# Key-side projections of a decoder layer, chunk by chunk of the depth into five open PSUM banks in place of matrix by matrix

## The chip, the cores and the metric

One Trainium2 chip, eight cores, one launch. Each core computes 64 of the 512 tokens and all cores run the same program on their own data. The metric is the device time of the slowest core in microseconds (us). The kernel before takes 336.79 us (median of three runs, 335.75 to 343.13). Two changes of this kernel can be told apart when they differ by about 2%, or 6.7 us.

## The reference, cut to what matters

The layer is: an RMS norm of x, one input projection, attention, an output projection with a residual, a second RMS norm, and a product-key expert layer that gathers 128 rows of `u` and `v` for every token; then a last norm.

```python
a = rms_norm(h, ln1_g[l])                     # (512, 1024)
proj = a @ w_in[l]                            # 1024 deep
q_n, kc, vc, kss, vss, kw, vw, gt, q_s, k_s, v_s = jnp.split(proj, split_idx, axis=-1)
o_n = nsa_attention(q_n, kc, vc, kss, vss, kw, vw, gt, ...)   # compressed, selected, window
o_s = swa_attention(q_s, k_s, v_s, sinks, slopes)             # 128 token window
h = h + concat([o_n, o_s]) @ w_out[l]
h = h + peer_ffn(rms_norm(h, ln2_g[l]), ...)  # uc = u[eidx]; vc = v[eidx]
```

The case is about five of the products of `a @ w_in`: kc, vc, kss, kw (128 columns each, all 512 tokens) and k_s (64 columns, used twice side by side, the last 256 tokens). Each has a depth of 1024, which is eight chunks of 128.

## The kernel before, in words

Everything is float32 in memory. The projections run on TensorE in its one-pass float32 format (fp32r), so each operand is split in two: a high part, written by ScalarE as a rounded copy, and a low part, which VectorE computes as the operand minus its high part. A product is then three matmuls: high by high, x low by weight high, x high by weight low. The norm's gain is multiplied in with the split of x; the norm's factor per token (rstd) comes in later, when the results leave PSUM, so the projections need not wait for it.

The stage that the change touches, from the start of the program:

- **SyncE** (`load`, L275) issues all large transfers on one queue in the order written: half of the kc weights, the small constants, x's chunk 0, the other half of kc, x's chunks 1 to 7, the vc matrix, the ks matrix (into the tile `t_n`), the core's own constants, the value weights, then after a wait on `k_low` the kw and the k_s matrices, the eight chunks of the query weights `w_q`, the tables. Behind waits come the hidden weights `w1` (two halves, the second after `rstd_spread`), `w2`, keys, the output weights and the expert query weights. In the trace x's chunks are the source `in_xT`; they land in region `r`.
- **ScalarE** makes `k_hi` of kc in two halves (L645) and `x_hi` chunk by chunk (L649), then `k_hi` of vc and ks (`split_k`, L615), the squares of x (L621), `k_hi` of kw, `v_hi` (L656), `k_hi` of k_s.
- **VectorE** makes `k_lo` and `x_lo` in the same order (L1045, L1048, L844), adds up the squares (L1059), makes `v_lo` (L1065).
- **TensorE** runs twelve warm-up matmuls on zeros (L423), then `project_k` for one matrix after the other: kc, vc, ks, then the sums of the squares over the partitions (L429 for the own tokens, L432 for all), then kw and k_s. `project_k` of kc follows x as it arrives (high product L340, then the two low products of the chunk before, L348 and L349); the other matrices run all eight high products first, then the sixteen low ones. Each matrix has a bank of its own (`K_BANK`). The weights lie in a ring of two matrices, and the semaphore `projected` counts matrices.
- **The rstd chain**: L432 on TensorE, then `ms` on VectorE (L1063), a power of minus one half on GpSimd (L790), `diag_r` on VectorE (L1068), and TensorE's L438, which spreads rstd over all partitions. Then `project_v` of the four token blocks, the queries (L454), hidden layer and attention, the output product (L415), and the expert layer, whose gathers are issued by GpSimd (L813) and consumed by VectorE (L1024) and TensorE (L603).

A matmul with 512 moving columns is written 128x512; the k_s matrix has 256 moving columns. In float32 the trace counts two instructions for one matmul; an fp32r matmul is one.

Of the kernel before, what the change touches and what calls it, by code (L numbers as in the profile page):

```python
# [17 lines left out]
ACT = mybir.ActivationFunctionType  # L18
# [6 lines left out]
P = 128  # L25
# [33 lines left out]
RAW_SLOT = {KC: 0, VC: 1, KS: 2, KW: 1, KSW: 0}  # L59
# [35 lines left out]
def program(nc, w, out):  # L95
# [100 lines left out]
    k_raw = [k_landed[:, 0], k_landed[:, 1], t_n[:, :, :].rearrange("p s (k c) -> p (s k) c", c=P)]  # L196
# [73 lines left out]
    with ctx, nc.Block() as block:  # L270

        @block.sync
        def _(sp):
# [35 lines left out]
            sp.wait_ge(S["projected"], 5)  # L309
# [16 lines left out]
        def _(pe):  # L326
            def project_k(n):

                width = SWA_KEYS if n == KSW else SEQ
                cols = slice(SEQ - width, SEQ)  # L330
                dst = ps[:, K_BANK[n], 0:width]
                behind = 1 if n == KC else KD
                if n > KC:
                    pe.wait_ge(S["k_high"], n)
                for k in range(KD + behind):
# [6 lines left out]
                    if b == 0 and n > KC:  # L342
                        pe.wait_ge(S["k_low"], n)
# [874 lines left out]
```

## Time and profile before

| | us |
|---|---|
| median of three runs | 336.79 |
| range of the three | 335.75 to 343.13 |
| the profiled execution's own time | 338.8 |
| its span, slowest core (core 3) | 337.0 |
| spans of the eight cores | 330.3 to 337.0 |
| TensorE busy, core 3 | 221.8 (66%) |
| VectorE busy | 173.1 (51%) |
| ScalarE busy | 94.2 (28%) |
| GpSimd busy | 94.9 (28%) |

The profile is of one execution, and its rows are of core 3 unless a group names another core. PE is TensorE's matmul unit, PEld its weight load, DVE is VectorE, ACT ScalarE, POOL GpSimd, SPq SyncE's queue. The granted clock (PEclk) is 1.00 at 2.4 GHz and 0.50 at 1.2 GHz. Ends of matmuls are modelled and overlap the next one, so the time that a matmul takes in a row of equal ones is the distance from one start to the next. A span begins with the first instruction; 338.8 less 337.0 is the 1.8 us around it.

### The profile page before, as it was taken

The numbers are of one execution on the slowest core, as the hardware profiler recorded it, in microseconds if no ns is written. First come the engines' busy times: TensorE is split into PE (matmuls) and PEld (weight loads), VectorE is DVE, ScalarE is ACT, GpSimd is POOL, SyncE is SP. The second block draws the span as 40 slices with busy tenths as digits, with TensorE's granted clock in tenths as the row PEclk, the third lists the DMA queues.
The fourth block names the chain that finished last, engine by engine and source line by source line (L and its number), as shares of the span: only waits on it lengthen the run. The fifth ranks groups of instructions, "written<-read, shape, count | busy, mean of one in ns | idle before, by whom it ended". The sixth has DMA issues, their size and how long they took to land.

```text
span 337.0 us, 3132 instructions; the slowest of 8 cores (330.3 to 337.0 us)
## 1 busy us (share of the span) xinstructions
PE 221.8 (66%) x1000; PEld 109.6 (33%) x1000; DVE 173.1 (51%) x483; ACT 94.2 (28%) x224; POOL 94.9 (28%) x90
## 2 busy tenths in 40 slices
PE   5899999999999853741845609444508446546571
PEld 4678896465764632310201102001002011011020
DVE  1785360147722481188843787344697344444611
ACT  3665061167550300311315102115102124121210
POOL 0102335012000173040573313633405233626000
PEclk9698998899999995895797556858567655755656
DMA  6999998999940089999699999999999999999940
GB/s 180 304 321 319 353 335 311 323 277 319 340 158 0 2 252 308 343 332 340 212 296 334 346 337 340 339 339 343 341 344 332 324 334 341 340 335 339 307 178 31
DMA packets 15280, 97.32 MB, mean 289 GB/s; under 512 B 1696, under 2 KB 2208, under 8 KB 6432
## 3 DMA queue, kind: packets, MB, share of 16 engines
q0 software_dynamic: 9792, 67.11, 59.5%
q1 hardware_dynamic: 5472, 30.01, 27.8%
q8 instruction: 8, 0.13, 0.1%
q14 instruction: 8, 0.07, 0.1%
HBM read 96.85 MB, written 0.26 MB: 288 GB/s over the span
## 4 chain that ended last, share of the span: by engine, by line
PE 37%; DMA 31%; DVE 11%; issue 8%; ACT 4%; POOL 4%; another core or an unknown queue 3%; SPq 0%; POOLq 0%; DVEq 0%
DMA wo<-in_uv,expert 22%; DMA v_rows<-in_uv,expert 6%; PE ps L603 5%; DVE vals L1024 4%; PE ps L348 3%; PE ps L340 3%; PE ps L349 3%; PE ps L398 3%; PE ps L569 3%; PE ps L454 3%; PE ps L368 2%; PE ps L415 2%; DMA r<-in_xT 2%; POOL v_rows L813 2%
## 5 line engine op out<-in xcount | busy, mean ns | idle before, releaser
L603 PE MATMUL ps<-v_rows,rstd_b 128*64 128x512 f32 x140 | 54.3, 920 | 48.8 <-ACT rstd_b L754 44.7
L603 PE MATMUL ps<-wo,rstd_b 128*64 128x512 f32 x116 | 43.8, 888 | 40.4 <-ACT rstd_b L754 40.4
L1024 DVE CUSTOM_DVE_ANT_0 vals<-v_rows,r 128x1024 f32<-128x1024 f32 x35 | 42.9, 1225 | 33.4 <-DMA v_rows<-in_uv,expert 32.3
L813 POOL DMA_INDIRECT v_rows<-in_uv,expert x32 | 37.7, 1179 | 48.6 <-PE ps L603 44.9
L1024 DVE CUSTOM_DVE_ANT_0 vals<-wo,r 128x1024 f32<-128x1024 f32 x29 | 35.5, 1225 | 26.4 <-DMA wo<-in_uv,expert 24.2
L813 POOL DMA_INDIRECT wo<-in_uv,expert x28 | 30.5, 1090 | 62.4 <-PE ps L603 55.6
L748 ACT ACTIVATE act_out<-act_in,stat 128x2 f32<-128x2 f32 x32 | 9.5, 295 | 134.3 <-DVE act_in L1024 134.3
L603 PEld LDWEIGHTS ps<-v_rows,rstd_b 128*64 128x64 f32 x140 | 12.4, 190 | 88.3 <-ACT rstd_b L754 67.0
L603 PEld LDWEIGHTS ps<-wo,rstd_b 128*64 128x64 f32 x116 | 9.9, 188 | 74.8 <-ACT rstd_b L754 60.9
L754 ACT ACTIVATE rstd_b<-tabs,wgt 128x64 f32<-128x64 f32 x64 | 18.8, 340 | 9.6 <-DVE wgt L1036 9.6
L569 PE MATMUL ps<-r 128*64 128x256 f32 x128 | 16.4, 414 | 0.3 <-DVE r L1111 0.3
L348 PE MATMUL ps<-x_lo,k_hi 128*128 128x512 f32 (+1 forms) x40 | 16.1, 409 | 0.0
L349 PE MATMUL ps<-x_hi,k_lo 128*128 128x512 f32 (+1 forms) x40 | 15.8, 403 | 0.0
L766 POOL TENSOR_TENSOR stat<-stat,half 128x1 f32<-128x1 f32 x3 | 1.7, 553 | 48.0 <-DVE stat L867 48.0
L340 PE MATMUL ps<-x_hi,k_hi 128*128 128x512 f32 (+1 forms) x40 | 12.2, 421 | 4.3 <-ACT x_hi L649 4.3
L1036 DVE SCALAR_TENSOR_TENSOR wgt<-act_out,rgsum,gate 128x2 f32<-128x2 f32 x32 | 7.1, 222 | 12.8 <-ACT act_out L748 12.8
L569 PEld LDWEIGHTS ps<-r 128*64 128x64 f32 x128 | 10.3, 151 | 5.2 <-issue 2.2
L398 PE MATMUL ps<-v_rows,vals 128*128 128x128 f32 (+1 forms) x80 | 10.7, 276 | 0.0
L340 PEld LDWEIGHTS ps<-x_hi,k_hi 128*128 128x128 f32 x40 | 8.1, 216 | 6.5 <-ACT x_hi L649 5.0
L398 PEld LDWEIGHTS ps<-v_rows,vals 128*128 128x128 f32 (+1 forms) x80 | 9.5, 181 | 1.7 <-issue 1.6
L358 PE MATMUL ps<-v_hi,x_hi 128*128 128x256 f32 (+2 forms) x32 | 10.1, 316 | 0.0
L627 ACT ACTIVATE r<-r,nmin 128x512 f32<-128x512 f32 (+1 forms) x12 | 7.8, 649 | 8.1 <-DVE nmin L881 7.9
(183 smaller groups left out, 338.3 us busy)
## 6 DMA issues: line engine op xcount, KB each, us to landing
r<-in_wq SPq DMA_DIRECT2D x4, 2048.0 KB, 19.0
r<-in_w_q SPq DMA_DIRECT2D x8, 512.0 KB, 12.5
r<-in_w SPq DMA_DIRECT2D x2, 2048.0 KB, 17.2
wo<-in_w_out SPq DMA_DIRECT2D x1, 4096.0 KB, 15.9
r<-in_xT SPq DMA_DIRECT2D x8, 256.0 KB, 7.6
k_raw<-in_w_k SPq DMA_DIRECT2D x3, 512.0 KB, 7.4
r<-in_w_v SPq DMA_DIRECT2D x1, 1376.0 KB, 14.8
keys<-in_keys SPq DMA_DIRECT2D x1, 1024.0 KB, 15.0
```

What stands on the lines that cost most here:

```text
L340: pe.matmul(dst, k_hi[:, n % 2, k, :], x_hi[:, k, cols], start=(k == 0), stop=False)
L348: pe.matmul(dst, k_hi[:, n % 2, b, :], x_lo[:, b, cols], start=False, stop=False)
L349: mm = pe.matmul(dst, k_lo[:, n % 2, b, :], x_hi[:, b, cols], start=False, stop=(b == KD - 1))
L358: pe.matmul(dst, x_hi[:, k, ts], v_hi[:, k, 0:width], start=(k == 0), stop=False)
L398: mm = pe.matmul(out_ps(n), vals[:, TT - chunks + c, cols], probsT[:, n % 2, c, :], start=(c == 0 and (n == 0 or kind == 0)), stop=(n == P ...
L454: mm = pe.matmul(ps[g * OWN:(g + 1) * OWN, Q_BANK, :], x_own[:, k, :], w_q[:, k, g * HALF:(g + 1) * HALF], start=(k == 0), stop=(k == KD - 1))
L569: mm = pe.matmul(ps[hp * OWN:(hp + 1) * OWN, PQ_BANK, 0:256], hT[:, b, g * OWN:(g + 1) * OWN], wq[i][:, k, hp * 256:(hp + 1) * 256], start ...
L603: mm = pe.matmul(ps[g * OWN:(g + 1) * OWN, MIX_BANK, :], spread[:, n % 4, :], v_part(n)[:, g * HALF:(g + 1) * HALF], start=False, stop=(n ...
L748: act.activation(act_out[:, cols], act_in[:, cols], ACT.Gelu_apprx_tanh, scale=stat[:, 6:7]).then_inc(S["geluded"], 1)
L754: act.activation(spread[:, n % 4, :], diag2, ACT.Copy, scale=wgt[:, n:n + 1]).then_inc(S["spread_set"], 1)
L813: pool.indirect_dma_start(rows, None, table, bass.IndirectOffsetOnAxis(ap=at, axis=0)).then_inc(got, 16)
L1024: dve.tensor_tensor_reduce(products, u_part(n), h_rep, 1.0, 0.0, ALU.mult, ALU.add, act_in[:, n:n + 1]).then_inc(S["dotted"], 1)
```

## The change

Loads, splits and products of the five key-side matrices go by chunk of the depth. The weights are laid out in memory as eight chunks of 128 x 640 (five kinds of 128 columns). SyncE issues weight chunk k and x chunk k in turns, with no wait in between; eight raw places hold all chunks (three in `k_raw`, four in `r`, one in `t_n`). ScalarE and VectorE split chunk k of the weights and chunk k of x one behind the other into a ring of three chunks. TensorE's `project_k(k)` runs 15 matmuls into five banks that stay open until the last chunk; `projected` counts chunks. The sums of the squares stand between chunks 6 and 7. The squares and their additions go between the splits of chunks 4 to 7. `v_lo` goes ahead of `ms` on VectorE. On GpSimd the clearing of `v_rows` 4 goes behind the additions to `blocks` and waits for `v_made`.

```diff
-RAW_SLOT = {KC: 0, VC: 1, KS: 2, KW: 1, KSW: 0}
+KINDS = 5
+K_RING = 3
...
+            for k in range(KD):
+                load(k_raw[k], w["w_k"][k].rearrange("p (n c) -> p n c", n=KINDS), k_in[k])
+                if k == 0:
+                    load(small[:, :], w["small"], small_in)
                 load(xT[:, k, :], w["xT"][k], xT_in[k])
-            load_k(VC)
-            load_k(KS)
             load(own[:, :], w["own"], own_in)
             load(v_raw, w["w_v"].rearrange("p (k c) -> p k c", k=KD), v_in)
-            sp.wait_ge(S["k_low"], VC)
-            load_k(KW)
-            load_k(KSW)
...
+            def project_k(k):
+
+                def products(weights, x, start, stop):
+                    for n in range(KINDS):
+                        width = SWA_KEYS if n == KSW else SEQ
+                        mm = pe.matmul(ps[:, K_BANK[n], 0:width], weights[:, k % K_RING, n, :], x[:, k, SEQ - width:],
+                                       start=start, stop=stop)
+                    return mm
+
+                pe.wait_ge(S["k_high"], k + 1)
+                pe.wait_ge(S["x_high"], k + 1)
+                products(k_hi, x_hi, k == 0, False)
+                pe.wait_ge(S["k_low"], k + 1)
+                products(k_lo, x_hi, False, False)
+                pe.wait_ge(S["x_low"], k + 1)
+                products(k_hi, x_lo, False, k == KD - 1).then_inc(S["projected"], 1)
...
-            for n in (KC, VC, KS):
-                project_k(n)
+            for k in range(KD - 1):
+                project_k(k)
...
             mm.then_inc(S["squares_summed"], 1)
-            project_k(KW)
-            project_k(KSW)
+            project_k(KD - 1)
...
+            def split(k):
+                act.wait_ge(k_in[k], 16)
+                if k >= K_RING:
+                    act.wait_ge(S["projected"], k - K_RING + 1)
+                act.copy(k_hi[:, k % K_RING], k_raw[k]).then_inc(S["k_high"], 1)
+                if k == 0:
+                    act.wait_ge(small_in, 16)
+                act.wait_ge(xT_in[k], 16)
+                act.activation(x_hi[:, k, :], xT[:, k, :], ACT.Copy, scale=gain1[:, k:k + 1]).then_inc(S["x_high"], 1)
...
             for k in range(KD):
...
+                split(k)
+                if k == 4:
+                    square(0)
+                    square(1)
+                if k == 5:
+                    square(2)
+                    square(3)
+                if k == 6:
+                    for kk in range(4, KD):
+                        square(kk)
             act.wait_ge(v_in, 16)
             act.copy(v_hi[:, :, :], v_raw).then_inc(S["v_high"], 1)
...
+            dve.wait_ge(S["v_high"], 1)
+            dve.tensor_tensor(v_lo[:, :, :], v_raw, v_hi[:, :, :].bitcast(F32), ALU.subtract).then_inc(S["v_low"], 1)
             dve.wait_ge(S["squares_summed"], 1)
             dve.tensor_scalar(ms[:, :], ps[:, SPREAD_BANK, 0:TT], 1.0 / D, EPS, ALU.mult, ALU.add).then_inc(S["mean_kept"], 1)
-            dve.wait_ge(S["v_high"], 1)
-            dve.tensor_tensor(v_lo[:, :, :], v_raw, v_hi[:, :, :].bitcast(F32), ALU.subtract).then_inc(S["v_low"], 1)
-            split_low(KSW)
```

TensorE, kernel before, around the sums of the squares (`own,r` is the square sum by ones; the rows ahead of it are the last of the ks matrix, those behind it the kw matrix, and then comes k_s with 256 columns):

```order
L348 MATMUL ps<-x_lo,k_hi 128x512
L349 MATMUL ps<-x_hi,k_lo 128x512
L429 MATMUL ps<-stat,own 128x1
L432 MATMUL ps<-own,r 128x1 x4
L340 MATMUL ps<-x_hi,k_hi 128x512 x8
```

TensorE, changed kernel, the same place (chunk 6's last rows, the sums, chunk 7 whole, and L419, which is L438 of before):

```order
L322 MATMUL ps<-x_lo,k_hi 128x512 x4
L322 MATMUL ps<-x_lo,k_hi 128x256
L411 MATMUL ps<-stat,own 128x1
L414 MATMUL ps<-own,r 128x1 x4
L322 MATMUL ps<-x_hi,k_hi 128x512 x4
L322 MATMUL ps<-x_hi,k_hi 128x256
L322 MATMUL ps<-x_hi,k_lo 128x512 x4
L322 MATMUL ps<-x_hi,k_lo 128x256
L322 MATMUL ps<-x_lo,k_hi 128x512 x4
L322 MATMUL ps<-x_lo,k_hi 128x256
L419 MATMUL ps<-r,own 128x512
```

Before, 72 of the 120 key-side matmuls stand ahead of the sums and 48 behind them (24 of 512 and 24 of 256 columns); after the change 105 stand ahead and 15 behind (12 and 3).

ScalarE, kernel before, from the end of the x splits to the copy of rstd (`r<-r` is a square):

```order
L615 CAST k_hi<-k_raw 128x1024
L615 CAST k_hi<-t_n 128x1024
L621 ACTIVATE r<-r 128x512 x8
L615 CAST k_hi<-k_raw 128x1024
L656 CAST v_hi<-r 128x2752
L615 CAST k_hi<-k_raw 128x1024
L659 COPY rstd_b<-ps 128x512
```

ScalarE, changed kernel, from the split of chunk 6:

```order
L596 CAST k_hi<-r 128x640
L600 ACTIVATE x_hi<-r,small 128x512
L607 ACTIVATE r<-r 128x512 x4
L596 CAST k_hi<-t_n 128x640
L600 ACTIVATE x_hi<-r,small 128x512
L639 CAST v_hi<-r 128x2752
L641 COPY rstd_b<-ps 128x512
```

The last four squares now stand between two splits of chunks, and `v_hi` stands behind the last split.

## Rows read from the trace of the kernel before

**Rows 1.** Timeline of GpSimd and chain of waits, expert stage: start us, us, what.
```profile
117.19 1.17 POOL L813 DMA_INDIRECT wo<-in_uv,expert  x1 [3.48 <-DVE expert L987]
...
216.72 21.08 DMA v_rows<-in_uv,expert
```
**Rows 2.** Timeline at the start, ScalarE and GpSimd: start, duration, [idle before <- releaser].
```profile
7.68 0.72 ACT L649 ACTIVATE x_hi<-r,small 128x512 fp32r<-128x512 f32 x1 [2.40 <-DMA r<-in_xT]
...
15.03 1.04 POOL L786 TENSOR_TENSOR x_own<-r,small 128x512 f32<-128x512 f32 x1 [14.20 <-DMA r<-in_xT]
```
**Rows 3.** Timeline of TensorE, from the warm-ups to the spread of rstd.
```profile
1.05 4.39 PE L423 MATMUL ps<-vals 128*128 128x128 f32 x24 [1.05 <-DVE vals L1039]
8.45 0.79 PE L340 MATMUL ps<-x_hi,k_hi 128*128 128x512 f32 x1 [3.02 <-ACT x_hi L649]
10.56 0.79 PE L340 MATMUL ps<-x_hi,k_hi 128*128 128x512 f32 x1 [1.32 <-ACT x_hi L649]
...
13.29 0.63 PE L340 MATMUL ps<-x_hi,k_hi 128*128 128x512 f32 x1
13.72 0.63 PE L348 MATMUL ps<-x_lo,k_hi 128*128 128x512 f32 x1
...
17.90 2.01 PE L340 MATMUL ps<-x_hi,k_hi 128*128 128x512 f32 x8
...
23.29 0.43 PE L349 MATMUL ps<-x_hi,k_lo 128*128 128x512 f32 x1
23.55 2.27 PE L340 MATMUL ps<-x_hi,k_hi 128*128 128x512 f32 x8
...
29.85 0.31 PE L429 MATMUL ps<-stat,own 128*128 128x1 f32 x2
...
37.49 1.11 PE L340 MATMUL ps<-x_hi,k_hi 128*128 128x256 f32 x8
...
40.35 1.02 PE L438 MATMUL ps<-r,own 128*128 128x512 f32 x2
```
**Rows 4.** Windows of core 3: busy us of each engine, granted clock, DMA share, GB/s.
```profile
6.00:8.00 2.00, 0.00 (x0) 0.00 (x0) 0.69 (x1) 0.32 (x1) 0.00 (x0) 0.88 0.98 301
...
14.00:16.00 2.00, 2.00 (x9) 1.62 (x9) 1.01 (x1) 1.38 (x2) 0.97 (x1) 0.91 0.97 322
...
24.00:36.00 12.00, 12.00 (x52) 10.20 (x52) 8.50 (x9) 5.98 (x6) 4.11 (x2) 0.81 0.99 327
```
**Rows 5.** Timeline of TensorE on core 0, and one of its windows.
```profile
7.40 0.50 PE L340 MATMUL ps<-x_hi,k_hi 128*128 128x512 f32 x1 [1.13 <-ACT x_hi L649]
10.21 0.79 PE L340 MATMUL ps<-x_hi,k_hi 128*128 128x512 f32 x1 [2.30 <-ACT x_hi L649]
...
16.00:18.00 2.00, 2.00 (x10) 1.67 (x9) 1.23 (x1) 0.29 (x1) 0.00 (x0) 0.98 1.08 354
```
**Rows 6.** Timeline of the rstd chain, VectorE and GpSimd.
```profile
31.27 0.16 DVE L1063 TENSOR_SCALAR ms<-ps 128x4 f32<-128x4 f32 x1 [3.14 <-PE ps L432]
31.35 3.02 DVE L1065 TENSOR_TENSOR v_lo<-r,v_hi 128x2752 fp32r<-128x2752 f32 x1
...
31.58 3.68 POOL L790 TENSOR_TENSOR rstd<-ms,half 128x4 f32<-128x4 f32 x1 [15.51 <-DVE ms L1063]
...
35.42 0.68 DVE L1068 TENSOR_TENSOR r<-small,rstd 128x512 f32<-128x512 f32 x1
```
**Rows 7.** Timeline of ScalarE and VectorE, splits and squares.
```profile
14.24 1.38 ACT L649 ACTIVATE x_hi<-r,small 128x512 fp32r<-128x512 f32 x2 [1.13 <-DMA r<-in_xT]
16.19 1.05 ACT L615 CAST k_hi<-k_raw 128x1024 fp32r<-128x1024 f32 x1 [0.57 <-DMA k_raw<-in_w_k]
...
25.30 0.64 ACT L621 ACTIVATE r<-r 128x512 f32<-128x512 f32 x1 [0.16 <-DVE r L1059]
...
26.78 2.48 ACT L656 CAST v_hi<-r 128x2752 fp32r<-128x2752 f32 x1
...
17.28 1.22 DVE L844 TENSOR_TENSOR k_lo<-k_raw,k_hi 128x1024 fp32r<-128x1024 f32 x1
```

More of the change, by code:

```diff
@@ L195, in program @@
     probsT = v_rows[:, 5, :].rearrange("p (s c q) -> p s c q", s=2, c=TT)
-    k_raw = [k_landed[:, 0], k_landed[:, 1], t_n[:, :, :].rearrange("p s (k c) -> p (s k) c", c=P)]
+    k_raw = [k_landed[:, k] for k in range(3)] + [part(r1, KD * SEQ + D + SEQ + i * KINDS * P, KINDS * P) for i in range(4)]
+    k_raw += [t_n[:, :, :].rearrange("p s c -> p (s c)")[:, 0:KINDS * P]]
+    k_raw = [a.rearrange("p (n c) -> p n c", n=KINDS) for a in k_raw]
     slots = [wo[:, 2 * i:2 * i + 2, :].rearrange("p k c -> p (k c)") for i in range(4)]
@@ L326, in _ @@
         def _(pe):
[L327 to L335, printed above, removed]
-                    if k < KD:
-                        if n == KC:
-                            pe.wait_ge(S["x_high"], k + 1)
-                            pe.wait_ge(S["kc_high"], k // (KD // 2) + 1)
-                        pe.matmul(dst, k_hi[:, n % 2, k, :], x_hi[:, k, cols], start=(k == 0), stop=False)
-                    b = k - behind
-                    if b == 0 and n > KC:
-                        pe.wait_ge(S["k_low"], n)
-                    if b >= 0:
-                        if n == KC:
-                            pe.wait_ge(S["x_low"], b + 1)
-                            pe.wait_ge(S["kc_low"], b // (KD // 2) + 1)
-                        pe.matmul(dst, k_hi[:, n % 2, b, :], x_lo[:, b, cols], start=False, stop=False)
-                        mm = pe.matmul(dst, k_lo[:, n % 2, b, :], x_hi[:, b, cols], start=False, stop=(b == KD - 1))
-                mm.then_inc(S["projected"], 1)
+            def project_k(k):
[12 more added lines that the diff above has]
+                products(k_hi, x_lo, False, k == KD - 1).then_inc(S["projected"], 1)
             def project_v(t):
@@ L798, in _ @@
             pool.wait_ge(tabs_in, 16)
-            pool.wait_ge(S["k_low"], KS)
+            pool.wait_ge(S["v_made"], TT)
+            pool.memset(v_rows[:, 4, :], 0.0).then_inc(S["qT_cleared"], 1)
             window_distances(0)
@@ L1061, in _ @@
-            split_low(KW)
+                if k == KD - 1:
+                    dve.wait_ge(own_in, 16)
+                    own_step.add(dve.tensor_scalar(nsink[:, :], sink, -1.0, None, ALU.mult))
+                    mean_square(0, xo, rstd_b[:, :], S["own_squared"])
+                split_low(k)
+                if k == 4:
+                    add_square(1)
+                if k == 5:
+                    add_square(2)
+                    add_square(3)
+                if k == 6:
+                    for kk in range(4, KD):
+                        add_square(kk)
@@ L1174, in layouts @@
                                    first(ln2_g).reshape(2, PAIRS, P).transpose(2, 1, 0).reshape(P, KD)] + pe, 1)),
-        "w_k": c(np.stack([chunked(a) for a in (kc, vc, ks, kw, np.concatenate([k_s, k_s], 1))])),
+        "w_k": c(np.concatenate([kc, vc, ks, kw, k_s, k_s], 1).reshape(KD, P, KINDS * P)),
         "w_q": c(np.concatenate(queries, 1).reshape(KD, P, D)),
```

87 lines of the change are left out of this document (23 added, 64 removed).

## The prediction

> **What bounds the kernel now.** I read the chain of waits first, then TensorE's timeline at the start, then the windows for its clock, then the engines that feed it. The last two thirds are the expert stage: the first gather is issued at 117.19 us and the chain then runs through gathers [rows 1]. Nothing there is changed, so what the first stage gains or loses moves the first gather, and the end with it. In the first stage TensorE is the bound: after 10.56 us it hardly rests until the spread of rstd, L438, at 40.35 [rows 3]. What this change is worth is therefore how far L438 moves.
>
> Three things make up those 40 us. **A thin start:** x's chunk 0 is there at 7.68 [rows 2], one matmul runs at 8.45, the next only at 10.56, since it needs x's chunk 1 [rows 3]. **A low clock:** the warm-ups end at 5.44, the granted clock falls within the window 6 to 8 (0.88) and is back at 1.00 only in the window 14 to 16 (0.91, so at about 14.3) [rows 4]. A 512-column matmul takes 0.43 us then (13.29 to 13.72) and 0.23 later ((2.01 - 0.39) / 7 in the row of eight at 17.90) [rows 3]. **A reduced clock:** 0.81 from 24 to 36 [rows 4], where one takes 0.263 (23.29 to 23.55) [rows 3]. It begins near 22.3.
>
> The rstd chain is hidden: `ms` at 31.27, the power from 31.58 to 35.26, `diag_r` from 35.42 to 36.10 [rows 6], so 4.8 us from `ms` to a possible L438, and TensorE comes 4.25 us later, at 40.35, because kw and k_s stand in between.
>
> **The change part by part.** The key-side work is the same: 96 matmuls of 512 columns and 24 of 256. One of 256 columns takes (1.11 - 0.28) / 7 = 0.12 us at full clock [rows 3], about 0.52 of a wide one. So a chunk is 12 + 3 x 0.52 = 13.6 units, the seven chunks ahead of the sums 94.9, a unit being 0.43, 0.227 or 0.263 us.
>
> *Start.* Ahead of x's chunk 0 now lie 320 + 88 + 256 = 664 KB instead of 600. From chunk 0 (600 KB, 7.68) to the last x chunk (2648 KB, 15.03) [rows 2] the queue landed 280 KB per us, so the start is 0.2 us later: 8.65. Each further chunk pair is 576 KB, 2.06 us, less than the 3.1 us that TensorE takes for it at full clock; chunk 7 is there at 22.3. Descriptors of 2560 bytes stand between the 2048 and the 4096 of before, so I cost them at nothing. The wait of SyncE on `k_low` goes; nothing on TensorE waited for what was behind it.
>
> *No hole behind the first matmul.* Chunk 0 gives 15 matmuls where kc gave one. TensorE runs through from 8.65 instead of 10.56. This is the whole gain. On core 3 the clock rose 3.7 us after 10.56, on core 0 about 5.8 us after 10.21 (0.98 in the window 16 to 18) [rows 5]. So the low stretch ends between 12.4 and 14.4 now; I take 13.4.
>
> *Banks and waits.* Taking five banks in turns is not shown for this product; where the bank changed from one matrix to the next the distance stayed 0.26 us (23.29 to 23.55) [rows 3], and the low product of 13.72 waited for a semaphore of its own at no cost, so I take zero for banks and waits. The bound above is a stop of 0.16 us at each chunk, which is what ScalarE's square at 25.30 lost to its wait for VectorE [rows 7]: 8 x 0.16 = 1.3 us, 1.1 of it ahead of the sums. Below it is zero, since no matmul gets shorter.
>
> *End of chunk 6.* By 13.4: 4.75 / 0.427 = 11.1 units. By 22.25: 8.85 / 0.227 = 39.0 more. The other 44.8 take 0.263 each: 11.8 us, end at 34.0 (33.5 with the early rise, 34.5 with the late one). From L429 (29.85) [rows 3] to `ms` (31.27) [rows 6] are 1.42 us: **`ms` at 35.4**, 4.1 us later than before, since 105 matmuls now stand ahead of the sums and not 72.
>
> *The rstd chain comes out.* `ms` at 35.4 plus 4.8 is **L438 at 40.2** (39.7 to 40.7). Chunk 7 takes 12 x 0.263 + 3 x 0.14 = 3.6 us, from 35.3 to 38.9, so TensorE then stands still for 1.3 us. Without that wait the gain would be 1.45 us; with it 0.15 is left on a core like core 3. A stall goes and another wait is late next.
>
> *Is something later than the sums?* ScalarE's split of chunk k waits for chunk k - 3. A split of 640 columns costs ScalarE about 0.7 (between 0.62 for 512 and 1.05 for 1024) plus 0.69 for x [rows 7], so 1.4 us against 3.1 or more on TensorE. Chunk 3 ends at 23.3; split 6 to 24.7; four squares at 0.64 + 0.16 [rows 7] to 27.9; split 7 to 29.3; `v_hi` 2.48 [rows 7] to 31.8; `v_lo` 3.02 [rows 6] to 34.8. That is 0.6 us ahead of `ms`, which stands behind it on VectorE: cost zero, but with little cover. Each 0.6 us by which TensorE were faster would then be lost in this queue. The own tokens' mean square and VectorE's last split (0.8 + 0.7) fit in ScalarE's `v_hi`.
>
> *Downstream.* On GpSimd the clearing for `qT` (0.95 us in the trace) now waits for `v_made`, near 54.7, and its readers run ten us later; the first half of `w1` is issued near 30 instead of 26, with the query weights still queued. Both zero.
>
> *Other cores.* On core 0 the first matmul ran at 7.40 in 0.50 us, so still at full clock; the clock fell in the hole of 2.3 us behind it [rows 5]. If TensorE starts at 7.6 there and never rests, the clock may never fall. Then 14.65 / 0.227 = 64.5 units are done by 22.25, the other 30.4 end at 30.2, split 6 waits for its data (20.3) and the queue above gives `v_lo` at 31.8: L438 at 36.7 instead of 40.7 on that core, 4 us earlier. Such cores were about half of the eight. The metric is the slowest, and core 3, the slowest here, is of the other kind; but which core is slowest changes once some are 4 us ahead. I put the mean gain of the slowest at 0.8 us, between 0.15 and 4.
>
> **Against the trace, by the Trainium skill.** The windows show 0.81 from 24 to 36 on this core [rows 4]. The Trainium skill, "TensorE: Matmul & The Clock Gate", section "Seeing it yourself", says that once three cores of a die run dense matmuls a peak-current limit takes the die to 13/16 of the clock and holds it while the load lasts. That speaks against the change: a denser start would bring the limit sooner, and chunk 7 with its 512-column matmuls would keep it up to the spread. By it the sum would lose some tenths of a us more; by the rows alone the reduced stretch starts at 22.3 as before.
>
> **The sum.** The profiled execution took 338.8 us; less 0.8 is 338.0. It lay 2.0 above the median, so the forecast for the median is 336.79 - 0.8 = **336.0 us**. A difference of 2% (6.7 us) is about what can be told from no change.
>
> **Rivals.**
> 1. *The clock stays up on the slowest core too.* For it: core 0's first matmul at full clock [rows 5]. Against it: on core 3 the clock was already down before x's chunk 0 arrived [rows 4], and this change doesn't bring that chunk sooner. Gain 3.6 to 4: 333.0 us. Chance 0.18.
> 2. *Slower: the new wait ahead of L438 lets the clock fall.* TensorE rests for 1.3 us just before the value projections; if the clock drops there, they start at 1.2 GHz. A low stretch lasts 3.7 to 5.8 us [rows 3, 5] at half the rate, so it costs 1.9 to 2.9 us: L438's gain of 0.15 is gone and the result is about 338.8 us on the slowest core. It decides if TensorE's rest ahead of L438 is long enough to bring the clock down; after the warm-ups, which ended at 5.44, the window 6 to 8 still shows 0.88, so the clock outlasted a rest of more than 1.3 us there [rows 3, 4], which speaks against it. Chance 0.15.
> 3. *The reduced clock comes sooner and stays longer.* If it starts 1.9 us earlier, 8.4 units cost 0.036 more each, 0.3 us; if it also covers the value projections (13 us at full clock, times 0.16) 2 us. Result 336.3 to 338.3, say 337.3. Chance 0.12.
> 4. *The rstd chain is not exposed,* since the cores' TensorE is slower for another reason: then L438 follows chunk 7 and the gain is up to 1.45: 335.3. Chance 0.05.
>
> **How the numbers follow.** The forecast has 0.50, the rivals 0.18, 0.15, 0.12 and 0.05. The forecast's own range is 335.0 to 337.5. The range for 8 in 10 reaches to rivals 1 and 2, and takes in the spread of the medians: 332.8 to 339.3. Faster by over 2% would need more than the whole start to vanish: 0.03. Slower by over 2% needs rivals 2 and 3 together with a bank cost: 0.04. Within 2%: 0.93.
>
> **What would show it.** In the changed profile: the first key-side matmul near 8.7 and no hole behind it (right) or a hole at chunk 1 (the load rate is wrong). `squares_summed` near 35 and `ms` 4 us later than before. An idle time of about 1.3 us ahead of L419, released by VectorE's `diag_r`. If TensorE has no wait there, the exposed chain was wrong. If `ms` comes late with the sums long done, it was `v_lo`. If the cores split in two groups by L419's start, 4 us apart, the clock stayed up on some. If the first gather moves by more than L419, something downstream that I cost at nothing has a price.

## The result, and the profile after

The changed kernel takes 334.05 us (median of 41 runs, 331.8 to 337.53), the kernel before, run beside it, 337.54 (41 runs, 335.17 to 344.54). The ratio is 0.9901 [0.9885, 0.9916], so 3.3 us less; the forecast was 0.8 less. Executions in which a die showed a lower clock and took 1 to 5% longer are left out of every ratio; they were half of those of the changed kernel in r_after and r_after3 and one in eleven of the kernel before's, which nothing here explains, and e2, e2b, e4 and e6 have no ratio since one execution of each was left.

The slowest core of the profiled execution (334.34 us) is again core 3. First the head of its page, then TensorE's timeline from the warm-ups to the query projections (start, duration, what, [idle before it <- releaser]).

```profile
span 332.5 us, 3136 instructions; the slowest of 8 cores (327.2 to 332.5 us)
```

```profile
1.05 5.49 PE L405 MATMUL ps<-vals 128*128 128x128 f32 x24 [1.05 <-DVE vals L1029]
7.06 1.28 PE L322 MATMUL ps<-x_hi,k_hi 128*128 128x512 f32 x5 [0.52 <-ACT x_hi L600]
8.17 1.21 PE L322 MATMUL ps<-x_hi,k_lo 128*128 128x512 f32 x5
9.22 1.21 PE L322 MATMUL ps<-x_lo,k_hi 128*128 128x512 f32 x5
...
13.39 1.21 PE L322 MATMUL ps<-x_hi,k_hi 128*128 128x512 f32 x5
...
16.68 1.36 PE L322 MATMUL ps<-x_hi,k_hi 128*128 128x512 f32 x5
...
30.89 0.31 PE L411 MATMUL ps<-stat,own 128*128 128x1 f32 x2
31.06 1.21 PE L414 MATMUL ps<-own,r 128*128 128x1 f32 x8
...
34.48 1.20 PE L322 MATMUL ps<-x_lo,k_hi 128*128 128x512 f32 x5
35.51 1.02 PE L419 MATMUL ps<-r,own 128*128 128x512 f32 x2
```

Beside [rows 3], four things are new. The first key-side matmul runs at 7.06, not 8.45. No idle time stands in any later row: 15 matmuls per chunk follow one another, where the kernel before had one and then a hole until 10.56. The row of 13.39 has a next start 1.04 us later, as that of 8.17, so TensorE runs at the full rate from the first chunk on; nothing ran at 0.43 us. From 16.68 the distance is 1.18 for the same five, the reduced clock. And the spread of rstd, L419 (L438 before), runs at 35.51, not 40.35, and with no idle time ahead of it.

The windows of the same core (busy us of each engine with counts, granted clock, DMA share, GB/s) show both clocks.

```profile
6.00:14.00 8.00, 7.48 (x36) 6.08 (x36) 4.83 (x7) 5.08 (x7) 0.00 (x0) 1.00 1.00 317
14.00:16.00 2.00, 2.00 (x11) 1.67 (x10) 0.66 (x2) 0.78 (x2) 0.00 (x0) 0.93 0.98 331
16.00:32.00 16.00, 16.00 (x74) 13.76 (x72) 14.75 (x19) 11.20 (x16) 1.12 (x1) 0.81 1.01 328
32.00:34.00 2.00, 2.00 (x11) 1.74 (x11) 0.64 (x3) 0.00 (x0) 1.03 (x1) 0.86 0.97 313
```

Before, the window 6 to 8 had 0.88 and 14 to 16 still 0.91 on the way up [rows 4]; now it is 1.00 until 14. The reduced clock of 0.81 comes near 15, where it came near 22.3. Seven of the eight cores keep the clock at the start. Core 6, whose first key-side matmul comes last (8.60), doesn't, as its windows show.

```profile
8.00:10.00 2.00, 1.41 (x4) 1.15 (x5) 1.47 (x2) 1.90 (x4) 0.00 (x0) 0.67 1.01 343
10.00:12.00 2.00, 2.00 (x7) 1.61 (x6) 2.00 (x4) 1.26 (x2) 0.00 (x0) 0.50 1.01 284
12.00:14.00 2.00, 2.00 (x11) 1.70 (x10) 0.17 (x1) 0.37 (x1) 0.00 (x0) 0.98 1.04 334
```

The rstd chain, VectorE and GpSimd of core 3, answers to [rows 6]:

```profile
29.14 3.03 DVE L1046 TENSOR_TENSOR v_lo<-r,v_hi 128x2752 fp32r<-128x2752 f32 x1 [0.52 <-ACT v_hi L639]
32.31 0.16 DVE L1048 TENSOR_SCALAR ms<-ps 128x4 f32<-128x4 f32 x1
32.61 1.03 POOL L772 TENSOR_TENSOR rstd<-ms,half 128x4 f32<-128x4 f32 x1 [10.56 <-DVE ms L1048]
33.68 0.69 DVE L1050 TENSOR_TENSOR r<-small,rstd 128x512 f32<-128x512 f32 x1 [1.21 <-POOL rstd L772]
```

`ms` is 1.0 us later than before (32.31 against 31.27). The power, the same instruction on the same 128 x 4 values, takes 1.03 us and not 3.68, and on VectorE nothing stands between `ms` and `diag_r` (L1050). So `diag_r` is done at 34.37, 2.1 us behind `ms`, and not 4.8. In the kernel before two instructions stood between them: `v_lo`, and behind it the split of k_s, which `diag_r` (35.42, [rows 6]) followed with no idle time.

```profile
34.28 1.22 DVE L844 TENSOR_TENSOR k_lo<-k_raw,k_hi 128x1024 fp32r<-128x1024 f32 x1
```

Behind L419 nothing changed: from it to the first gather are 76.64 us now (112.15) and were 76.84 (117.19, [rows 1]).

```profile
112.15 1.17 POOL L795 DMA_INDIRECT wo<-in_uv,expert  x1 [3.47 <-DVE expert L977]
```

Over the eight cores the mean start of the spread went from 40.24 to 36.24 and that of the first gather from 116.16 to 112.70, 3.5 us, which is what the time shows.

### The profile page after: what moved, and what is told of

The parts are those of the page before. It is cut to its first block, busy times and chain, and to the rows that moved or that the text cites. A ratio compares the mean times of both kernels' runs of the same rounds, so it can differ in the third digit from the quotient of the medians.

```text
span 332.5 us, 3136 instructions; the slowest of 8 cores (327.2 to 332.5 us)
## 1 busy us (share of the span) xinstructions
PE 214.4 (64%) x1000; PEld 108.5 (33%) x1000; DVE 173.9 (52%) x485; ACT 94.2 (28%) x226; POOL 90.0 (27%) x90
## 3 DMA queue, kind: packets, MB, share of 16 engines
q1 hardware_dynamic: 5760, 30.01, 27.6%
## 4 chain that ended last, share of the span: by engine, by line
PE 38%; DMA 31%; DVE 11%; issue 8%; ACT 4%; another core or an unknown queue 4%; POOL 3%; SPq 0%; POOLq 0%; DVEq 0%; ACTq 0%
DMA wo<-in_uv,expert 23%; PE ps L322 8%; DMA v_rows<-in_uv,expert 6%; PE ps L584 5%; DVE vals L1014 4%; PE ps L350 3%; PE ps L380 3%; PE ps L550 3%; PE ps L442 3%; POOL v_rows L795 2%; PE ps L435 2%; PE ps L397 2%; PE ps L359 2%; DMA r<-in_xT 1%
## 5 line engine op out<-in xcount | busy, mean ns | idle before, releaser
L584 PE MATMUL ps<-v_rows,rstd_b 128*64 128x512 f32 x140 | 52.4, 887 | 53.4 <-ACT rstd_b L736 50.5
L584 PE MATMUL ps<-wo,rstd_b 128*64 128x512 f32 x116 | 39.3, 804 | 42.3 <-ACT rstd_b L736 42.3
L795 POOL DMA_INDIRECT v_rows<-in_uv,expert x32 | 35.7, 1114 | 53.3 <-PE ps L584 49.4
L795 POOL DMA_INDIRECT wo<-in_uv,expert x28 | 29.1, 1038 | 63.2 <-PE ps L584 55.9
L584 PEld LDWEIGHTS ps<-v_rows,rstd_b 128*64 128x64 f32 x140 | 11.7, 182 | 90.6 <-ACT rstd_b L736 71.7
L584 PEld LDWEIGHTS ps<-wo,rstd_b 128*64 128x64 f32 x116 | 9.1, 174 | 74.0 <-ACT rstd_b L736 62.6
L322 PE MATMUL ps<-x_hi,k_hi 128*128 128x512 f32 (+1 forms) x40 | 10.6, 398 | 0.5 <-ACT x_hi L600 0.5
L322 PE MATMUL ps<-x_lo,k_hi 128*128 128x512 f32 (+1 forms) x40 | 10.4, 393 | 0.0
L322 PE MATMUL ps<-x_hi,k_lo 128*128 128x512 f32 (+1 forms) x40 | 10.3, 390 | 0.0
L341 PE MATMUL ps<-v_lo,x_hi 128*128 128x256 f32 (+2 forms) x32 | 9.5, 298 | 0.0
```

The lines of the kernel that those rows point to most:

```text
L322: mm = pe.matmul(ps[:, K_BANK[n], 0:width], weights[:, k % K_RING, n, :], x[:, k, SEQ - width:], start=start, stop=stop)
L341: pe.matmul(dst, x_hi[:, k, ts], v_lo[:, k, 0:width], start=False, stop=False)
L584: mm = pe.matmul(ps[g * OWN:(g + 1) * OWN, MIX_BANK, :], spread[:, n % 4, :], v_part(n)[:, g * HALF:(g + 1) * HALF], start=False, stop=(n ...
L795: pool.indirect_dma_start(rows, None, table, bass.IndirectOffsetOnAxis(ap=at, axis=0)).then_inc(got, 16)
```

## The experiments

Three theories stood. *Work per byte:* the kernel before gets one matmul's worth of matrix (three matmuls) from each chunk of x and so waits for loads at any clock; the changed one gets fifteen from a chunk pair. *Clock:* the gain is the clock kept at the start. *Chain:* the power is short when VectorE isn't running `v_lo` beside it. The kernels ran in five groups on four chips, each beside the kernel before. One trait of the traces matters: the profiles above and the four traces of the third group (e7, e8, e9, r_after2) show the 0.81 stretch on every core; the traces of the other four groups don't show it in the first 36 us, but for two cores of e6_warm18.

**e1_fill, e1b_fill: the kernel before with its clock kept.** Six more warm-ups, and four small matmuls on zeros in the hole behind the first key-side one.

```diff
-WARM_UPS = 12
+WARM_UPS = 18
+FILLERS = 4
...
+                        if n == KC and k == 0:
+                            for _ in range(FILLERS):
+                                pe.matmul(ps[:, SPREAD_BANK, 0:P], zeros, zeros, start=True, stop=True)
```

> The kernel before with 18 warm-ups in place of 12 and 4 more matmuls on zeros behind the first key-side matmul, nothing else. Theory A (most of the gain is the granted clock, which fell in the rests of the thin start and no longer falls): the clock stays at 1.00 from the warm-ups on in most cores, 512-column matmuls take 0.23 us from 10.6 us on, L438 comes 1.5 to 2.5 us earlier than the 38.9 to 40.9 of before, and the time is 0.4 to 0.7% below before. Rival B (the gain is the work done in the hole, whatever the clock): the clock of 10 to 14 us does not matter to the end, because the reduced clock of 0.81 only starts sooner; the time is within 0.2% of before.

> The kernel before with 18 warm-ups and 4 fillers, again, beside the changed kernel on one chip. Theory A: 0.4% or more of the changed kernel's gain is here as well, ratio to before 0.994 to 0.997. Rival C (with x's chunks giving three matmuls each, TensorE is held by the loads until some 15 us at any clock): 0.997 to 1.000.

Ratios 0.9986 [0.9965, 1.0006] and 0.998 [0.9943, 1.0017]. From 8 to 30 the granted clock was 1.00 on seven of the eight cores in e1_fill and on all eight in e1b_fill; core 3 of e1_fill lost it in a hole of 2.66 us. TensorE of core 3 in e1b_fill:

```profile
7.71 0.50 PE L341 MATMUL ps<-x_hi,k_hi 128*128 128x512 f32 x1 [0.41 <-ACT x_hi L653]
8.05 1.05 PE L344 MATMUL ps<-vals 128*128 128x128 f32 x8
10.05 0.50 PE L341 MATMUL ps<-x_hi,k_hi 128*128 128x512 f32 x1 [0.94 <-ACT x_hi L653]
...
15.72 0.50 PE L352 MATMUL ps<-x_lo,k_hi 128*128 128x512 f32 x1 [0.37 <-DVE x_lo L1052]
16.06 0.40 PE L353 MATMUL ps<-x_hi,k_lo 128*128 128x512 f32 x1
16.29 2.00 PE L341 MATMUL ps<-x_hi,k_hi 128*128 128x512 f32 x8
```

At the full rate it is through with what it has and waits for the last parts of x until 15.72; the second matrix starts at 16.29. L438 comes at 37.08 on the mean of the cores, against 37.49 in the kernel before on that chip (r_before2, below). By these two traces the clock alone is worth 0.4 us in the old order (the cores of one trace lie up to 1.8 apart). Both intervals reach 1, so the times don't show even that: the clock is not the sole cause.

**e5_before_cold and e3_cold, e3b_cold: one warm-up in place of twelve,** in the kernel before and in the changed one.

```diff
-WARM_UPS = 12
+WARM_UPS = 1
```

> The kernel before with 1 warm-up matmul in place of 12. Theory A (in the kernel before the warm-ups are of no use, since the clock falls in the thin start anyway): ratio to before 0.998 to 1.002. Rival B (the warm-ups keep the clock in enough cores): 1.003 to 1.008.

> The changed kernel with 1 warm-up matmul in place of 12. Theory A (the clock that stays up is the larger part of the gain): the first key-side matmuls run at 1.2 GHz (0.43 us) for 3.5 to 6 us in every core, the spread L419 comes 1.9 to 2.9 us later than in the changed kernel less what the later start of the 0.81 stretch gives back (up to 1 us), ratio to before 0.994 to 0.998. Rival B (the gain is the filled hole and not the clock): ratio 0.990 to 0.992.

> The changed kernel with 1 warm-up matmul, again, beside the changed kernel on one chip. Theory A (most of the missed gain is the clock): 0.3 to 0.6% above the changed kernel of this group. Rival C (the gain is early work per loaded byte; a slow first chunk is mostly hidden by the wait for the second pair of chunks and, where a stretch at 0.81 exists, by its later start): 0.0 to 0.3% above it.

The kernel before doesn't notice: 1.0005 [0.9979, 1.0031]. The changed kernel with one warm-up is still faster than the kernel before: 0.9929 [0.9913, 0.9946] and, on another chip, 0.9957 [0.9928, 0.9986]. The first lies between the two forecasts for e3_cold and decides for neither. Its timeline (core 0) shows the low rate for the first 5.8 us:

```profile
6.10 2.26 PE L322 MATMUL ps<-x_hi,k_hi 128*128 128x512 f32 x5 [4.26 <-ACT x_hi L600]
8.15 2.12 PE L322 MATMUL ps<-x_hi,k_lo 128*128 128x512 f32 x5
10.07 2.01 PE L322 MATMUL ps<-x_lo,k_hi 128*128 128x512 f32 x5
11.92 1.21 PE L322 MATMUL ps<-x_hi,k_hi 128*128 128x512 f32 x5
```

**r_after, r_after3 (the changed kernel) and r_before, r_before2 (the kernel before),** for a trace of each on the chips of these groups.

> The changed kernel, unchanged, for its trace and ratio on the chip of this group. Theory A: L419 at 34 to 36 and ratio 0.988 to 0.992 on any chip, since the gain is in the first 12 us. Rival B (the gain depends on a reduced clock of 0.81 that this chip may not have): ratio outside 0.987 to 0.993.

> The kernel before, unchanged, for its trace on the chip of this group. Theory A: the granted clock falls in the rest behind the first key-side matmul on most cores and L438 comes at 38.5 to 41. Rival B: on a chip without a stretch at 0.81 it comes at 36 to 38, so that the gain has to come from somewhere else.

> The changed kernel, unchanged, as the reference of this group: ratio to before 0.988 to 0.995.

> The kernel before, unchanged, for its trace on the same chip: first key-side matmul at 7.5 to 8.0 us on average over the cores.

Changed: 0.9941 [0.9909, 0.9973] and 0.9945 [0.9901, 0.9988]. All of the following ran on one chip, means over the eight cores:

| | first key-side matmul | own sum, L429 / L411 | spread, L438 / L419 |
|---|---|---|---|
| before (r_before2) | 7.21 | 28.05 | 37.49 |
| before, clock kept (e1b_fill) | 7.76 | 27.64 | 37.08 |
| changed, one warm-up (e3b_cold) | 7.10 | 31.27 | 36.03 |
| changed (r_after3) | 7.10 | 30.14 | 34.98 |

So the change brings 1.5 us at the spread with the low clock at its start on every core, and 2.5 as it is. In r_after3 the clock fell on cores 0, 5 and 6 (0.57 to 0.61 from 8 to 12) and stayed up on five. What it is worth on a core is read from cores of the two traces that start alike: at 7.61 with the clock kept (core 3 of r_after3) the spread is at 33.99, at 7.70 and 7.80 without it (cores 4 and 7 of e3b_cold) at 36.46 and 36.53, 2.5 us; where the first matmul comes at 5.85 to 6.19, three cores in each, the means are 34.46 and 35.49, 1.0 us, of which 0.7 is there at L411 already. It is less on such a core because, with the clock kept, it rests ahead of chunk 1 (0.55 to 1.38 us); with the low clock the slower matmuls fill that time and there is no rest:

```profile
8.01 1.21 PE L322 MATMUL ps<-x_lo,k_hi 128*128 128x512 f32 x5
10.60 1.26 PE L322 MATMUL ps<-x_hi,k_hi 128*128 128x512 f32 x5 [1.38 <-ACT x_hi L600]
```

(r_after3, core 2; there is no later idle time ahead of L411.) In the old order the same clock is worth 0.4. The times don't show it in the new order either: the ratios of the changed kernel with one warm-up and with twelve overlap, 0.9957 and 0.9945 on this chip.

**e8_x_first: the changed kernel, loads in the old order.** The instructions are the same; weight chunk 0 goes first, then all of x, then weight chunks 1 to 7.

```diff
+            load(k_raw[0], w["w_k"][0].rearrange("p (n c) -> p n c", n=KINDS), k_in[0])
+            load(small[:, :], w["small"], small_in)
             for k in range(KD):
-                load(k_raw[k], w["w_k"][k].rearrange("p (n c) -> p n c", n=KINDS), k_in[k])
-                if k == 0:
-                    load(small[:, :], w["small"], small_in)
                 load(xT[:, k, :], w["xT"][k], xT_in[k])
+            for k in range(1, KD):
+                load(k_raw[k], w["w_k"][k].rearrange("p (n c) -> p n c", n=KINDS), k_in[k])
```

> The changed kernel with another order of the loads alone: weight chunk 0, the constants, all eight x chunks, then weight chunks 1 to 7. The instructions of all other engines are those of the changed kernel. Theory A (the gain is that a loaded pair of chunks gives TensorE 15 matmuls early, so work per loaded byte): chunk 1 starts near 16.5 us after a hole of 5 us or more, the spread comes at 38.5 to 42 us, and the time is 0.3 to 1.0% above before, so the whole gain is lost. Rival B (the gain is in the order on TensorE, five open banks, fewer waits): ratio to before below 0.996.

338.95 us, 1.007 [1.0035, 1.0105] of the kernel before, where the changed kernel on the same chip (r_after2) has 0.9905. The mean spread is at 42.3 instead of 36.05. TensorE of core 5:

```profile
8.49 1.20 PE L323 MATMUL ps<-x_lo,k_hi 128*128 128x512 f32 x5
15.80 2.26 PE L323 MATMUL ps<-x_hi,k_hi 128*128 128x512 f32 x5 [6.11 <-ACT x_hi L601]
17.86 2.12 PE L323 MATMUL ps<-x_hi,k_lo 128*128 128x512 f32 x5
19.78 1.35 PE L323 MATMUL ps<-x_lo,k_hi 128*128 128x512 f32 x5
```

The hole of 6.11 us is the time of seven x chunks (1792 KB at the 280 KB per us of the prediction are 6.4), and the matmuls behind it are at half rate. The banks and the instructions don't make the gain by themselves; without loads that feed TensorE 15 matmuls per pair of chunks it is lost.

**e2_vlo_behind, e2b_vlo_behind: the changed kernel with `v_lo` behind `ms`,** as the kernel before has it.

```diff
-            dve.wait_ge(S["v_high"], 1)
-            dve.tensor_tensor(v_lo[:, :, :], v_raw, v_hi[:, :, :].bitcast(F32), ALU.subtract).then_inc(S["v_low"], 1)
             dve.wait_ge(S["squares_summed"], 1)
             dve.tensor_scalar(ms[:, :], ps[:, SPREAD_BANK, 0:TT], 1.0 / D, EPS, ALU.mult, ALU.add).then_inc(S["mean_kept"], 1)
+            dve.wait_ge(S["v_high"], 1)
+            dve.tensor_tensor(v_lo[:, :, :], v_raw, v_hi[:, :, :].bitcast(F32), ALU.subtract).then_inc(S["v_low"], 1)
```

> The changed kernel with v_lo behind ms on VectorE, as it stood in the kernel before. Theory A (GpSimd's power is held up while VectorE runs v_lo beside it; with v_lo ahead it takes 1.03 us in place of 3.68): the power takes about 3.7 us again, diag_r comes 4.8 us after ms, TensorE rests 1.2 to 1.8 us ahead of the spread L419, and the time is about 0.4% above the changed kernel's, ratio to before 0.993 to 0.997. Rival B (the power is short for another reason): it stays at 1.03, TensorE has no rest, ratio 0.990 as in the changed kernel.

> The changed kernel with v_lo behind ms, again, beside the changed kernel on one chip. The power takes 3.68 us beside v_lo; TensorE rests ahead of the spread for 1.3 to 1.6 us at full clock and 0.9 to 1.4 us with a stretch at 0.81. If the exposed chain is what the prediction over-counted, the time is 0.3 to 0.45% above the changed kernel of this group; if v_lo ahead of ms costs as much as it saves (it held ms by 1 us and more on a chip without the 0.81 stretch), within 0.15%.

Each has a single run that can be compared (330.7 us both), so no ratio; the changed kernel's three on the second chip are 329.4 to 331.1, so the time shows no difference. The traces do. This is core 4 of e2b_vlo_behind, three engines:

```profile
30.48 0.16 DVE L1046 TENSOR_SCALAR ms<-ps 128x4 f32<-128x4 f32 x1 [1.14 <-PE ps L414]
30.55 3.02 DVE L1048 TENSOR_TENSOR v_lo<-r,v_hi 128x2752 fp32r<-128x2752 f32 x1
34.49 0.69 DVE L1050 TENSOR_TENSOR r<-small,rstd 128x512 f32<-128x512 f32 x1 [0.93 <-POOL rstd L772]
...
30.78 3.68 POOL L772 TENSOR_TENSOR rstd<-ms,half 128x4 f32<-128x4 f32 x1 [8.00 <-DVE ms L1046]
...
35.24 1.13 PE L419 MATMUL ps<-r,own 128*128 128x512 f32 x2 [1.58 <-DVE r L1050]
```

The 3.68 is back, and with it a rest of TensorE of 1.54 to 1.59 us ahead of L419 on every core: the wait that was forecast for the changed kernel. Two things make it. `diag_r` (L1050) now stands behind `v_lo` on VectorE, which is free for it at 33.57, where with the times of the changed kernel (1.37 us from `ms` to `diag_r`) it would have started at 31.85: 1.7 us. Then it waits for the power until 34.49: another 0.9. The mean spread is 1.1 us later than in r_after3 on the same chip (36.12 against 34.98), and so is the first gather (110.67 against 109.53), while the own sum is not (30.15 against 30.14).

That the order on VectorE counts by itself is shown by a core of the kernel before on which `v_lo` started just behind the power (r_before2, core 5):

```profile
28.90 3.02 DVE L1065 TENSOR_TENSOR v_lo<-r,v_hi 128x2752 fp32r<-128x2752 f32 x1 [0.19 <-ACT v_hi L656]
31.85 1.21 DVE L844 TENSOR_TENSOR k_lo<-k_raw,k_hi 128x1024 fp32r<-128x1024 f32 x1
32.98 0.68 DVE L1068 TENSOR_TENSOR r<-small,rstd 128x512 f32<-128x512 f32 x1
...
28.85 1.03 POOL L790 TENSOR_TENSOR rstd<-ms,half 128x4 f32<-128x4 f32 x1 [14.25 <-DVE ms L1063]
```

The power takes 1.03 here with `v_lo` beside it, and is done at 29.88, yet `diag_r` starts at 32.98, since it stands behind `v_lo` and the split of k_s. `ms` was at 28.54, so the chain is 5.1 us long with a short power.

**e4_vlo_ahead: the kernel before with `v_lo` ahead of `ms`.**

```diff
-            dve.wait_ge(S["squares_summed"], 1)
-            dve.tensor_scalar(ms[:, :], ps[:, SPREAD_BANK, 0:TT], 1.0 / D, EPS, ALU.mult, ALU.add).then_inc(S["mean_kept"], 1)
             dve.wait_ge(S["v_high"], 1)
             dve.tensor_tensor(v_lo[:, :, :], v_raw, v_hi[:, :, :].bitcast(F32), ALU.subtract).then_inc(S["v_low"], 1)
+            dve.wait_ge(S["squares_summed"], 1)
+            dve.tensor_scalar(ms[:, :], ps[:, SPREAD_BANK, 0:TT], 1.0 / D, EPS, ALU.mult, ALU.add).then_inc(S["mean_kept"], 1)
```

> The kernel before with v_lo ahead of ms on VectorE. Theory A (the power is held up by v_lo beside it): the power takes 1.0 to 2.3 us (the split of k_s may still run beside it) in place of 3.68, ms comes about 1 us later, and L438 does not move, since it waits for kw and k_s. Rival B: the power stays at 3.68.

One run can be compared, 333.5 us. Behind `ms` now stands a split of the weights, 1.22 us, and beside it the power takes 1.88 (core 2, VectorE and GpSimd):

```profile
32.08 1.22 DVE L844 TENSOR_TENSOR k_lo<-k_raw,k_hi 128x1024 fp32r<-128x1024 f32 x1
...
32.30 1.88 POOL L790 TENSOR_TENSOR rstd<-ms,half 128x4 f32<-128x4 f32 x1 [17.27 <-DVE ms L1065]
```

In both traces the power ends 0.9 us behind VectorE's instruction (34.46 and 33.57; 34.18 and 33.30). The mean spread is 37.9 against 38.2 in r_before, and TensorE has no rest ahead of L438 on any core: kw and k_s hide the chain in the old order, as the prediction had it.

**e7_split_vlo and e9_split_warm16: `v_lo` in two halves,** the second behind `diag_r`; e9 has 16 warm-ups as well.

```diff
-            dve.tensor_tensor(v_lo[:, :, :], v_raw, v_hi[:, :, :].bitcast(F32), ALU.subtract).then_inc(S["v_low"], 1)
+            dve.tensor_tensor(v_lo[:, 0:4, :], v_raw[:, 0:4, :], v_hi[:, 0:4, :].bitcast(F32), ALU.subtract).then_inc(S["v_low"], 1)
...
+            dve.tensor_tensor(v_lo[:, 4:8, :], v_raw[:, 4:8, :], v_hi[:, 4:8, :].bitcast(F32), ALU.subtract).then_inc(S["v_low"], 1)
```

> The changed kernel with v_lo in two halves: depth chunks 0 to 3 ahead of ms, chunks 4 to 7 behind diag_r; the first value projection waits for the second half at its fifth chunk. Theory A (on a chip without the 0.81 stretch ms waits for v_lo: it came 2.2 to 4.6 us behind the sums' first matmul in place of 1.3): ms follows the sums within 1.5 us of L411 in nearly all cores, the power stays at 1.03 us, the rest ahead of the spread goes, and the time is 0.2 to 0.4% below the changed kernel of this group. Rival B (the slowest core is one that started late and never waited for v_lo): within 0.1% of the changed kernel.

> The kernel of e7 with 16 warm-up matmuls in place of 12, which end near 7.0 us. Theory A (the late cores decide and lose their clock between warm-ups and first chunk): fewer cores at 1.2 GHz at 10 us, slowest spread about 1 us earlier than in e7, time 0.1 to 0.3% below e7. Rival B (a late core is late by its data, and a chunk at 1.2 GHz is then hidden by the next chunk's arrival): the same as e7 within 0.1%.

> The changed kernel, unchanged, on the chip of this group: ratio to before 0.988 to 0.995.

They were made since `v_lo` does hold `ms` up where TensorE is quick. On core 4 of r_after3, TensorE and VectorE:

```profile
28.98 1.03 PE L414 MATMUL ps<-own,r 128*128 128x1 f32 x8
...
34.83 1.13 PE L419 MATMUL ps<-r,own 128*128 128x512 f32 x2 [1.59 <-DVE r L1050]
...
29.77 3.03 DVE L1046 TENSOR_TENSOR v_lo<-r,v_hi 128x2752 fp32r<-128x2752 f32 x1 [0.62 <-ACT v_hi L639]
32.71 0.16 DVE L1048 TENSOR_SCALAR ms<-ps 128x4 f32<-128x4 f32 x1
```

The sums are done at 30.01 and `ms` starts at 32.71; TensorE rests for 1.59. Four of the eight cores of r_after3 have such a rest (0.58 to 1.59), up to 2.25 in r_after. But e7 and e9 ran on a chip with the 0.81 stretch, on which the changed kernel has no rest on any core. Beside 0.9905 [0.9876, 0.9935] of the changed kernel there, e7 has 0.9917 [0.9884, 0.995] and e9 0.99 [0.9863, 0.9936]: no difference. Whether the split is worth something where the stretch is missing was not tried.

**e6_warm18: the changed kernel with 18 warm-ups.** The diff is `WARM_UPS = 18`.

> The changed kernel with 18 warm-up matmuls in place of 12, which end near 7.6 us. Cores whose first x chunk comes late (8.4 and 8.6 us on cores 4 and 6 of the changed kernel, which ran at 1.2 GHz for a while) keep their clock; cores whose chunk comes at 5.9 start up to 1.7 us later. Theory A (the slowest core is one that lost its clock): ratio to before 0.985 to 0.989. Rival B (the slowest core is set in the gathers or starts later now): 0.989 to 0.993.

One run can be compared (329.2 us), so nothing follows.

**e10_contig: the kernel before with each half of its first weights in one piece of memory,** to see whether the layout brings the first matmul sooner.

```diff
-                load(k_raw[RAW_SLOT[KC]][:, cols], w["w_k"][KC].rearrange("p (k c) -> p k c", k=KD)[:, cols], kc_in[a])
+                load(k_raw[RAW_SLOT[KC]][:, cols], w["w_kc"][a].rearrange("p (k c) -> p k c", k=KD // 2), kc_in[a])
```

> The kernel before with the two halves of the kc weights stored each as one contiguous block of 256 KB in place of 2 KB pieces out of rows of 4 KB; instructions and order are unchanged. In the traces so far the first key-side matmul ran at 7.0 us on average in the changed kernel and at 7.7 in the one before, with more bytes ahead of it. If the layout of the first load makes that difference: first matmul at 7.0 to 7.3 on average and ratio 0.997 to 0.9995. If it is chance or the order of the loads: 7.5 to 8.0 and 0.998 to 1.002.

The mean first matmul is at 6.87, against 7.21 in r_before2 on that chip, but the time is 1.0021 [1.0, 1.0043]. Over all traces the changed kernel itself has means of 6.87 to 7.10 and the kernel before 7.21 to 7.98; what makes the difference isn't settled.

## Why the prediction was right or wrong

The time is inside the range; the gain is four times the forecast, so the case that was called likeliest is not the one that came. L419 was forecast at 40.2 and came at 35.51. On core 3 the clock takes 2.5 us off the forecast and the earlier start 1.9, the sooner reduced clock adds 1.1, and the chain behind the sums takes off 1.6 (4.6 us from L411 to L419, where 6.2 were forecast). Step by step:

*No hole behind the first matmul.* Right on core 3 and on the cores that start late; the four that start at 5.89 to 6.19 have one of 0.5 to 1.4 us ahead of chunk 1, where before every core had one, of 0.5 to 2.3 us. Without it there is no gain (e8). But it isn't the whole gain, as the prediction called it. On the chip of the table, of 2.5 us at the spread the clock is 1.05 (e3b_cold) and the place of `v_lo` 1.1 (e2b_vlo_behind); what is left, 0.3, is an estimate, as no kernel had both taken away. The other two are worth so much only in the new order: in the old one the clock brings 0.4, and the shorter chain (e4_vlo_ahead) takes away no rest of TensorE.

*Low clock until 13.4.* Wrong: rival 1, rated 0.18, came true on seven of eight cores. With the prediction's own units, 94.9 of 0.227 or 0.263 us, a kept clock moves the end of chunk 6 from 34.0 to 31.5. For core 3 the argument against it was that x's chunk 0 would come no sooner. It came sooner:

*Start at 8.65.* The first matmul ran at 7.06; that moves 31.5 to 29.6. The load rate was read as if x waited for all that lies ahead of it at 280 KB per us. Why it came sooner stays open, and it may be luck: core 3 of the kernel before had 8.81 and 7.05 in its other two traces, and on the chip of the table the means of the two kernels are 7.21 and 7.10.

*Reduced clock from 22.3.* It began near 15.3 (0.93 in the window 14 to 16), which brings 29.6 back to 30.7; 30.89 was measured. Here the rule that the prediction weighed, that of the Trainium skill, "TensorE: Matmul & The Clock Gate", section "Seeing it yourself", was the better guide: a denser start brings the 13/16 limit sooner, and the trace agrees (0.81 in the window 16 to 32). The traces of r_after and r_after3 don't: with the same dense matmuls on all cores the granted clock is 1.00 from 16 to 36, so the rule doesn't hold in every execution. The term is 1.1 us where "some tenths" were given.

*The rstd chain of 4.8 us comes out.* The step that failed outright. The chain took 2.1 us, so L419 wasn't held and follows chunk 7: 35.51, not 40.2. The 4.8 us were a reading of the old order on VectorE: `diag_r` stood behind `v_lo` and the split of k_s there, and started when the split let it (35.42 behind the row of 34.28). The change takes both away from between `ms` and `diag_r`. The prediction read the 3.68 us of the power as the chain's main cost, but they were its duration beside `v_lo`, with its end 0.9 us behind that of `v_lo` [rows 6], and in the kernel before they didn't even set the chain: with a power of 1.03 it was 5.1 long (r_before2, core 5). e2b_vlo_behind puts `v_lo` back and shows both parts, 1.7 us of order and 0.9 of the power. The Trainium skill, "GPSIMD Engine Reference", section "8. Key points", says that GpSimd shares its interfaces to SBUF with VectorE and contends with VectorE instructions that have two SBUF inputs; `v_lo` is one, and the traces agree where VectorE's instruction was already running (1.88 and 3.68 us for the power). Where the power started first, it took 1.03. Rival 4, that the chain is not exposed, had 0.05, and for a different reason.

*`v_lo` ends 0.6 ahead of `ms`.* On core 3 it ends 0.14 ahead (32.17, 32.31); on cores 1, 5 and 7 it held `ms` by 0.4 to 0.7. "Little cover" was right, and in the traces without the 0.81 stretch the cover is gone.

*Banks, waits and everything downstream at zero.* Right: five matmuls in 1.05 us at the distance of before, and 76.64 against 76.84 us from the spread to the first gather.

*Rivals 2 and 3.* In the profile TensorE had no rest ahead of L419 in which the clock could fall, so rival 2 never arose there. But what it describes does happen: on core 2 of e3b_cold, behind a rest of 2.24 us, the value projections start at half rate, and the first gather comes 76.1 us behind L419, not 74.6 as in r_after3.

```profile
38.00:40.00 2.00, 2.00 (x11) 2.00 (x11) 1.57 (x5) 1.03 (x3) 0.00 (x0) 0.50 1.05 336
```

A rest of 2.25 us on core 5 of r_after did not bring the clock down. Rival 3's sooner limit came, and was outweighed.

The size: where the stretch is missing the gain is 1.8 to 2.0 us (0.9941, 0.9945), where it is there 3.2 to 3.3 (0.9905, 0.9901). The intervals of these ratios overlap, so the difference is not shown to be real. The rests behind `v_lo` on the first kind would explain some 0.5 us of it at the spread (3.7 us over eight cores in r_after3); the rest was not taken apart.

## What to carry to other kernels

While TensorE starts on data that is still being loaded, count how much work each loaded byte releases before counting clocks: at the spread a kept clock was worth 0.4 us where the loads held TensorE, and up to 2.5 on a core where they didn't. A duration read from a trace belongs to what ran beside it; when a change moves an instruction away from a neighbour or to one, read both rows and their ends before the old number goes into the sum. The time between two instructions of a chain also belongs to what stands between them in their engine's order: look there first, even when a long instruction on another engine seems to fill it. An instruction that is put ahead of a short one on a shared queue has a cover that shrinks as the rest gets faster.

## What the runs showed of the hardware

GpSimd's power on 128 x 4 values took 1.03 us alone, 1.88 when a VectorE subtraction of 1.22 us was already running and 3.68 with one of 3.02, ending 0.9 us behind it both times. When the power started first it took 1.03 in spite of `v_lo`, though `v_lo` started only 0.05 us later (r_before2, core 5) or 0.22 (e1b_fill, core 3: 28.71 and 28.93). So it is held until VectorE's instruction ends, or not at all. The reduced clock of 0.81 came in the first 36 us in some groups and not in others, with the same kernels. And the granted clock of a row can say 1.00 while matmuls run at half rate; core 0 of e3_cold, whose matmuls at 8.15 and 10.07 stand 0.4 us apart:

```profile
8.00:10.00 2.00, 2.00 (x7) 1.61 (x6) 1.12 (x2) 1.71 (x3) 0.00 (x0) 1.00 0.98 309
```

The distance of the matmuls is the safer reading.
